# The last down projection taken segment by segment, and fewer waits ahead of the first up and down blocks, in a hybrid decoder layer on eight cores

### What does this kernel compute?

```python
D_MODEL, D_FF, FFN_CONV, EPS = 2048, 5632, 3, 1e-6

def rmsnorm(x, w):
    xf = x.astype(jnp.float32)
    r = lax.rsqrt(jnp.mean(xf * xf, axis=-1, keepdims=True) + EPS)
    return (xf * r).astype(x.dtype) * w

def hybrid_layer(h, seg_lens, states, params):
    ...
    h = h + jnp.concatenate([y_ssd, y_ml], axis=-1) @ w_out
    up = rmsnorm(h, norm2_w) @ w_up
    up, ffn_new = causal_dwconv(up, ffn_buf, ffn_conv_w, ffn_conv_b)
    gate, val = jnp.split(up, 2, axis=-1)
    h = h + (jax.nn.silu(gate) * val) @ w_down
    ...
    return h, new_states

def reference(...):
    ...
    y_prompt = rmsnorm(hp, final_norm_w)[:, N_META:]
    y_sample = rmsnorm(hs, final_norm_w)
```

### What was edited?

Three things. The down projection's first block takes PSUM banks 3 to 5 instead of 0 to 2 and waits for `gT` 42; `gT` 43 is waited for at the block's last step. The up projection's first block starts behind `hm` 15 and `xn2` 14; the sum `n2` is put between its steps 7 and 8, and `xn2` 15 is waited for at its last step. The last down block, 15, runs all 44 steps for one segment after the other instead of three segments at each step; the sums `nf` of segments 0 and 1 are put into the stream of the next segment, at its step 24. VectorE and ScalarE follow by segment, and `y` is computed and stored in 48 pieces, 128 x 384 each, in the order of the segments, instead of 16 of 128 x 1,152.

```diff
--- before.py
+++ after.py
@@ -489,10 +489,12 @@
                     m = e.matmul(bank(b)[:, 0:L], lhsT=o2k, rhs=sst[i % 2][:, 0:L], start=True, stop=True)
                 m.then_inc(s_pe, pe("nm_ps", i))
 
-            def chan_block(kind, k, w0, src, segs, b0, name):
+            def chan_block(kind, k, w0, src, segs, b0, name, before=None):
 
                 w = unit(kind, k)
                 for kc in range(KC):
+                    if before and kc in before:
+                        before[kc]()
                     for si, (o, n) in enumerate(segs):
                         m = e.matmul(bank(b0 + si)[:, 0:n], lhsT=w[:, kc * 128:kc * 128 + 128], rhs=src[:, kc, o:o + n], start=kc == 0, stop=kc == KC - 1)
                 m.then_inc(s_pe, pe("w_used", (kind, k)))
@@ -968,14 +970,17 @@
                 if j >= 2:
                     e.wait_ge(s_dve, at["hm", j - 2])
                 chan_block("p", 16 + j, 0, ygM, SEG_T, 3 * (j % 2), ("p2", j))
-            e.wait_ge(s_dve, at["acc2", 15])
-            for si, (o, n) in enumerate(SEG_T):
-                if si == 0:
-                    e.wait_ge(s_dve, at["hm", 14])
-                m = e.matmul(bank(si)[:, 0:n], lhsT=o2k, rhs=acc2[:, o:o + n], start=True, stop=True)
-            m.then_inc(s_pe, pe("n2"))
-
-            e.wait_ge(s_act, at["xn2", 15])
+            def n2_sum():
+                e.wait_ge(s_dve, at["acc2", 15])
+                for si, (o, n) in enumerate(SEG_T):
+                    m = e.matmul(bank(si)[:, 0:n], lhsT=o2k, rhs=acc2[:, o:o + n], start=True, stop=True)
+                m.then_inc(s_pe, pe("n2"))
+
+            def last_xn2():
+                e.wait_ge(s_act, at["xn2", 15])
+
+            e.wait_ge(s_dve, at["hm", 15])
+            e.wait_ge(s_act, at["xn2", 14])
             for j in range(44):
                 for gv in range(2):
                     b0 = 3 * ((gv + 1) % 2)
@@ -983,17 +988,28 @@
                         e.wait_ge(s_dve, at["up_in", j - 1, gv])
                     elif gv == 1:
                         e.wait_ge(s_act, at["r2"])
-                    chan_block("up", 2 * j + gv, 0, xn2, SEG_T, b0, ("up", j, gv))
-
-            e.wait_ge(s_dve, at["gT", 43])
-            for j in range(16):
-                b0 = 3 * (j % 2)
+                    chan_block("up", 2 * j + gv, 0, xn2, SEG_T, b0, ("up", j, gv), {8: n2_sum, 15: last_xn2} if (j, gv) == (0, 0) else None)
+
+            def nf_sum(si):
+                o, n = SEG_Y[si]
+                e.wait_ge(s_dve, at["accs", 15, si])
+                e.matmul(bank(3 + si)[:, 0:n], lhsT=o2k, rhs=accf[:, o:o + n], start=True, stop=True).then_inc(s_pe, pe("nf", si))
+
+            e.wait_ge(s_dve, at["gT", 42])
+            for j in range(15):
+                b0 = 3 * ((j + 1) % 2)
                 if j >= 2:
                     e.wait_ge(s_dve, at["h2", j - 2])
+                elif j == 1:
+                    e.wait_ge(s_dve, at["up_in", 43, 1])
+                else:
+                    e.wait_ge(s_dve, at["up_in", 43, 0])
                 for kc in range(44):
                     i = 44 * j + kc
                     if i % 16 == 0:
                         unit("dn", i // 16)
+                    if i == 43:
+                        e.wait_ge(s_dve, at["gT", 43])
                     w = ring[SLOT["dn", i // 16]]
                     for si, (o, n) in enumerate(SEG_Y):
                         m = e.matmul(bank(b0 + si)[:, 0:n], lhsT=w[:, (i % 16) * 128:(i % 16) * 128 + 128], rhs=gT[kc][:, o:o + n], start=kc == 0, stop=kc == 43)
@@ -1002,10 +1018,19 @@
                     elif kc == 43:
                         m.then_inc(s_pe, pe())
                 at["dn", j] = pe.n
-            e.wait_ge(s_dve, at["accf", 15])
+            e.wait_ge(s_dve, at["h2", 13])
             for si, (o, n) in enumerate(SEG_Y):
-                m = e.matmul(bank(si)[:, 0:n], lhsT=o2k, rhs=accf[:, o:o + n], start=True, stop=True)
-                m.then_inc(s_pe, pe("nf", si))
+                for kc in range(44):
+                    i = 660 + kc
+                    if si == 0 and i % 16 == 0:
+                        unit("dn", i // 16)
+                    if si and kc == 24:
+                        if si == 1:
+                            e.wait_ge(s_dve, at["h2", 14])
+                        nf_sum(si - 1)
+                    m = e.matmul(bank(si)[:, 0:n], lhsT=ring[SLOT["dn", i // 16]][:, (i % 16) * 128:(i % 16) * 128 + 128], rhs=gT[kc][:, o:o + n], start=kc == 0, stop=kc == 43)
+                m.then_inc(s_pe, pe("dn15", si))
+            nf_sum(2)
 
 
         def act_prog(e):
@@ -1354,17 +1379,28 @@
                 e.activation(out=caf[0][:, 0:CW2 - 2], in_=caf[0][:, 0:CW2 - 2], func=AF.Silu).then_inc(s_act, act("g_silu", j))
 
             e.activation(out=rsm[:, 0:1], in_=rsm[:, 1:2], func=AF.Exp).then_inc(s_act, act())
-            for j in range(16):
-                for si, (o, n) in enumerate(SEG_Y):
-                    e.wait_ge(s_dve, at["h2", j])
-                    if (j, si) != (0, 0):
-                        e.wait_ge(s_dve, at["accs", j if si else j - 1, (si - 1) % 3])
-                    e.activation(out=sqf, in_=h2[j][:, o:o + n], func=AF.Square).then_inc(s_act, act("sqf", j, si))
-            for si, (o, n) in enumerate(SEG_Y):
+            def sq_f(j, si):
+                o, n = SEG_Y[si]
+                e.wait_ge(s_dve, at["h2s", si] if j == 15 else at["h2", j])
+                if (j, si) != (0, 0):
+                    e.wait_ge(s_dve, at["accs", j if si else j - 1, (si - 1) % 3])
+                e.activation(out=sqf, in_=h2[j][:, o:o + n], func=AF.Square).then_inc(s_act, act("sqf", j, si))
+
+            def r_f(si):
+                o, n = SEG_Y[si]
                 e.wait_ge(s_pe, at["nf", si])
-                e.activation(out=accf[:, o:o + n], in_=bank(si)[:, 0:n], func=AF.Ln, bias=EPS).then_inc(s_act, act())
+                e.activation(out=accf[:, o:o + n], in_=bank(3 + si)[:, 0:n], func=AF.Ln, bias=EPS).then_inc(s_act, act())
                 own()
                 e.activation(out=accf[:, o:o + n], in_=accf[:, o:o + n], func=AF.Exp, scale=-0.5).then_inc(s_act, act("rf", si))
+            for j in range(15):
+                for si in range(3):
+                    sq_f(j, si)
+            sq_f(15, 0)
+            sq_f(15, 1)
+            r_f(0)
+            sq_f(15, 2)
+            r_f(1)
+            r_f(2)
 
 
         def dve_prog(e):
@@ -1892,11 +1928,11 @@
                 tt(gT[j][:, FT - 2:TY].rearrange("p (s t) -> p s t", t=8), caf[0][:, FT:CW2].rearrange("p (s t) -> p s t", t=10)[:, :, 0:8],
                    caf[1][:, FT:CW2].rearrange("p (s t) -> p s t", t=10)[:, :, 0:8], ALU.mult, "gT", j)
 
-            for j in range(16):
+            for j in range(15):
                 e.wait_ge(s_pe, at["dn", j])
                 e.wait_ge(s_h2[j % 4], at["h2_in", j])
                 for si, (o, n) in enumerate(SEG_Y):
-                    tt(h2[j][:, o:o + n], h2[j][:, o:o + n], bank(3 * (j % 2) + si)[:, 0:n], ALU.add, "h2", j)
+                    tt(h2[j][:, o:o + n], h2[j][:, o:o + n], bank(3 * ((j + 1) % 2) + si)[:, 0:n], ALU.add, "h2", j)
                 for si, (o, n) in enumerate(SEG_Y):
                     e.wait_ge(s_act, at["sqf", j, si])
                     own()
@@ -1904,10 +1940,27 @@
                         copy(accf[:, o:o + n], sqf, "accs", j, si)
                     else:
                         tt(accf[:, o:o + n], accf[:, o:o + n], sqf, ALU.add, "accs", j, si)
-                at["accf", j] = dve.n
-            e.wait_ge(s_act, at["rf", 2])
-            for j in range(16):
-                stt(h2[j], h2[j], fnw[:, j:j + 1], accf, ALU.mult, ALU.mult, "y", j)
+
+            def last_block(si):
+                o, n = SEG_Y[si]
+                e.wait_ge(s_pe, at["dn15", si])
+                tt(h2[15][:, o:o + n], h2[15][:, o:o + n], bank(si)[:, 0:n], ALU.add, "h2s", si)
+                e.wait_ge(s_act, at["sqf", 15, si])
+                own()
+                tt(accf[:, o:o + n], accf[:, o:o + n], sqf, ALU.add, "accs", 15, si)
+
+            def final(si, js):
+                o, n = SEG_Y[si]
+                e.wait_ge(s_act, at["rf", si])
+                for j in js:
+                    stt(h2[j][:, o:o + n], h2[j][:, o:o + n], fnw[:, j:j + 1], accf[:, o:o + n], ALU.mult, ALU.mult, "y", j, si)
+            e.wait_ge(s_h2[3], at["h2_in", 15])
+            last_block(0)
+            last_block(1)
+            final(0, range(16))
+            last_block(2)
+            for si in (1, 2):
+                final(si, range(16))
 
 
         def pool_prog(e):
@@ -2106,9 +2159,10 @@
                 if j >= 4:
                     e.wait_ge(s_dve, at["h2", j - 4])
                 e.dma_start(out=h2[j], in_=hms[j]).then_inc(s_h2[j % 4], n_h2[j % 4]("h2_in", j))
-            for j in range(16):
-                e.wait_ge(s_dve, at["y", j])
```

(5 more changed lines are left out.)

### Where does the old version spend its time?

One profiled execution on the slowest core, in us unless ns is written; L12 is line 12 of the kernel. 1 busy time (PEld: TensorE's weight loads), 2 busy tenths in 40 slices (PEclk: granted clock), 3 DMA queues, 4 the chain that ended last, 5 costly groups with the idle time before them and its releaser, 6 DMA issues.

```text
span 3030.1 us, 44907 instructions; the slowest of 8 cores (2998.8 to 3030.1 us)
## 1 busy us (share of the span) xinstructions
PE 2706.4 (89%) x16943; PEld 1562.7 (52%) x16943; DVE 1475.0 (49%) x1867; ACT 970.1 (32%) x1942; POOL 154.6 (5%) x298
## 2 busy tenths in 40 slices
PE   5998998999778899877858889899999999899995
PEld 5445565554345566544535545445555555466663
DVE  5553355654346665644435533355666666511113
ACT  2342333552235555423334332222233232200000
POOL 0000000000000000000000000000000000000000
PEclk9999998999889999999989999889999999999997
DMA  7242453448984434379898766533344443244444
GB/s 191 49 72 33 106 132 50 91 89 219 230 218 87 91 74 106 72 211 259 227 218 195 198 148 166 138 60 67 67 77 70 71 73 67 55 96 99 95 81 144
DMA packets 123618, 362.91 MB, mean 120 GB/s; under 512 B 32624, under 2 KB 49656, under 8 KB 112266
## 3 DMA queue, kind: packets, MB, share of 16 engines
q0 software_dynamic: 42048, 152.37, 30.5%
q1 hardware_dynamic: 70702, 188.76, 19.8%
q10 hardware_dynamic: 10656, 18.91, 2.2%
HBM read 417.88 MB, written 94.46 MB: 169 GB/s over the span
## 4 chain that ended last, share of the span: by engine, by line
PE 74%; DMA 12%; DVE 6%; issue 3%; ACT 2%; SPq 1%; DVEq 0%; ACTq 0%
PE ps L497 38%; PE ps L508 14%; PE ps L999 11%; DMA s_ssd<-arena 4%; DVE arena L1375 4%; PE ps L732 3%; DVE arena L1378 2%; PE ps L902 2%; DMA s_C<-arena 2%; DMA arena<-vsp 1%; DMA arena<-xpre 1%; DMA arena<-st_C 1%; DMA ogs<-arena 1%; DMA arena<-st_ssd 1%; DMA hms<-arena 1%
## 5 line engine op out<-in xcount | busy, mean ns | idle before, releaser
L497 PE MATMUL ps<-arena 128*128 128x512 bf16 (+3 forms) x6816 | 1150.0, 331 | 9.4 <-ACT arena L1334 5.8
L497 PEld LDWEIGHTS ps<-arena 128*128 128x128 bf16 x6816 | 578.6, 99 | 578.7 <-issue 99.6
L508 PE MATMUL ps<-arena 128*114 128x512 bf16 (+2 forms) x2784 | 652.3, 386 | 14.1 <-ACT arena L1064 8.2
L1378 DVE SCALAR_TENSOR_TENSOR arena<-arena,pps 128x1184 f32<-128x1184 f32 (+5 forms) x309 | 436.7, 1417 | 285.5 <-ACT arena L1352 82.0
L1375 DVE TENSOR_TENSOR arena<-arena 128x1024 bf16<-128x1024 f32 (+13 forms) x367 | 354.5, 987 | 269.7 <-ACT arena L1186 109.2
L508 PEld LDWEIGHTS ps<-arena 128*114 128x114 bf16 (+2 forms) x2784 | 359.6, 132 | 241.2 <-issue 31.8
L999 PE MATMUL ps<-arena 128*128 128x384 bf16 x2112 | 344.7, 327 | 8.2 <-DVE arena L1375 8.2
L1375 DVE TENSOR_TENSOR arena<-arena,ps 128x384 f32<-128x384 f32 (+4 forms) x185 | 158.1, 869 | 390.7 <-PE ps L999 261.8
L1922 POOL DMA_DIRECT2D arena<-wu x290 | 153.1, 529 | 2812.1 <-PE ps L497 1153.6
L1375 DVE TENSOR_TENSOR arena<-ps,arena 128x1026 f32<-128x1026 f32 (+3 forms) x224 | 174.4, 811 | 224.3 <-PE ps L497 97.5
L999 PEld LDWEIGHTS ps<-arena 128*128 128x128 bf16 x2112 | 207.0, 98 | 145.9 <-issue 9.9
(11 more groups left out here) (239 smaller groups left out, 1882.9 us busy)
## 6 DMA issues: line engine op xcount, KB each, us to landing
arena<-wu POOLq DMA_DIRECT2D x290, 512.0 KB, 5.5
arena<-st_ssd SPq DMA_DIRECT2D x16, 1024.0 KB, 7.0
s_ssd<-arena SPq DMA_DIRECT2D x16, 1024.0 KB, 10.6
arena<-st_C SPq DMA_DIRECT2D x16, 1024.0 KB, 7.4
s_C<-arena SPq DMA_DIRECT2D x16, 1024.0 KB, 9.3
arena<-xres SPq DMA_DIRECT2D x16, 577.0 KB, 10.0
h1s<-arena SPq DMA_DIRECT2D x16, 577.0 KB, 9.7
arena<-h1s SPq DMA_DIRECT2D x16, 577.0 KB, 7.1
```

Source lines behind the costliest of these rows:

```text
L497: m = e.matmul(bank(b0 + si)[:, 0:n], lhsT=w[:, kc * 128:kc * 128 + 128], rhs=src[:, kc, o:o + n], start=kc == 0, stop=kc == KC - 1)
L508: m = e.matmul(out[0:L, :], lhsT=src[:, kc, off:off + L], rhs=w[:, (kc % 4) * 512:(kc % 4) * 512 + 512], start=kc == 0, stop=kc == KC - 1)
L1378: return e.scalar_tensor_tensor(out=out, in0=a, scalar=s, in1=b, op0=op0, op1=op1).then_inc(s_dve, dve(*ev))
```

### What were the times without the change?

| | us |
|---|---|
| time, median of 3 runs (lowest to highest) | 3029.12 (3026.94 to 3029.41) |
| profiled execution, span of its slowest core (5) | 3030.1 |
| spans of the eight cores in it | 2998.8 to 3030.1 |
| TensorE busy on core 5 | 2706.4 (89%) |
| VectorE busy | 1475.0 (49%) |
| ScalarE busy | 970.1 (32%) |
| matmuls of the up projection's helper, L497 | 1150.0 |
| matmuls of the down projection, L999 | 344.7 |

### What was expected?

TensorE was taken to bound both touched stages, with the store of y setting the end; 8.2 (wait) + 1 (slow start) + 0 (up block) + 10 (end) = 19 us off 3029.1 gave 3010 us, range 3001 to 3019.

### What happened to the run time?

Faster: a run takes 0.79% less time than it did.

| | before | after |
|---|---|---|
| ratio after to before (95% interval) | | 0.9921 (0.9893 to 0.9948) |
| times that the ratio compares, us | 3026.94 to 3029.41 | 2998.2 and 3004.78 |
| profiled execution: slowest core, us | 3030.1 (core 5) | 3003.2 (core 1) |
| mean of the eight cores' spans, us | 3011.9 | 2994.2 |

The change is faster by 0.8%: 0.9921 of 3029.12 is 3005, 24 us less (16 to 32 by the interval). Two of the four runs of the new kernel (3241 and 3360 us, with a mean clock of 0.81 to 0.87 on all four cores of one die) and one of four of the kernel before (3303 us) fell into a slower state, and the ratio leaves them out.

A forecast was written before the change was run, and what follows sets the result against it.

The forecast's parts named there:

- The down blocks' start: First down block: waiting for block 42 of gT instead of the last removes TensorE's wait of 8.2 us.
- the slow clock behind it: First down block: the slow start behind the removed gap goes too, about 1 us.
- the later loads of h2: Down blocks: loads of h2 start no earlier, but are needed only a block (21 us) later.
- The first up block: Up projection: gain 0, as its second block still waits for ScalarE's logarithm, 16.29 us late behind the hms stores.
- the head start: End: the first store is issued some 4 to 5 us before TensorE's end, 17 us earlier than before.
- the price of small packets: End: 82 ns per packet of 1,536 bytes, so the stores take 31.5 us against 25.6, 6 us off the gain.
- the stores back to back: End: the stores of y follow each other without a break in both kernels.
- The two sums inside TensorE's stream: Last down block: the two norm sums now put into TensorE's stream cost 1.3 us.
- the prediction's own sum: Whole kernel: 8.2 + 1 + 10 = 19 us saved of 3029.1, giving 3010.
- Without a price for small packets: Stores at the end: if small packets cost nothing more, the kernel takes 3005 us.
- a tail that grows by 25 us: End, strongest way to slower: tail grows 25 us or more beyond the first parts' savings, for 3036; slower 0.02.
- stores at half the rate: End: 48 small stores at less than half the present rate, one cause of the 3036 us case; slower 0.02.

### Why was the prediction right, and where a term was wrong?

**The main cause.** The change is faster by 24 us (16 to 32) for two things that hold on all eight cores. TensorE no longer waits 8.2 us for the last block of gT between the up and the down blocks; and the end follows 25.6 us behind the last matmul of the down blocks instead of 39.6. With the first alone the kernel took 0.9951 of the time before, with the second alone 0.9947, with both and without the first up block's part 0.9932, and with that part alone 0.9999. The forecast was 3010 us (3001 to 3019) for 3029; 0.9921 gives 3005, on the forecast's side and in its range.

**The down blocks' start: mechanism right, term a little small.** The prediction took 8.2 us for the wait and 1 us for the slow clock behind it. Made alone, this part took 8.4 us off the gap and 2.0 us off the down blocks (345.4 to 343.4). TensorE's granted clock falls from 2.4 towards 1.2 GHz in such a gap (0.79 on average over it) and stays low in the first matmuls behind it: 0.93 over 25 us behind the gap, 1.00 without one. That the later loads of h2 would give nothing back was right: VectorE's first addition waited for TensorE, not for the load.

**The first up block: no gain, as forecast and for the reason given, but a likely loss that was not.** The forecast was no gain, as ScalarE's logarithm waits for the stores of hms and TensorE's second block needs the banks that it frees. TensorE started earlier and then waited 13.4 us (mean of the cores) instead of 4.7 for it. With the logarithm moved ahead of that wait, the stretch from VectorE's last addition to `hm` to the first down block became 12.0 us shorter and the kernel took 0.9909 of the time before. So a gain was there, behind a wait that the change left where it was. 10.8 of the 12.0 us are TensorE's waits (15.6 to 4.8), and the mean clock over the 70 us around that place rose from 0.89 to 0.98; what the moved logarithm would bring without the earlier start was not run.

The part seems to cost something as it stands. With the 8.4 us of the later gap added where the gap was removed, that stretch took 721.0 and 722.3 us in the two profiles with this part and 715.3 to 720.1 in the five without it (cores at full clock), and ScalarE waited 17.6 and 18.9 us for the stores of hms against 14.2 to 16.6. Single cores differ by more than 10 us, so the 4 us are likely and not shown. The load of the next unit of weights is issued 11 to 13 us behind that addition with this part, and 15 to 17 us without it, while the DMA engines are full (share 1.04 in the 15 us behind it, core 4 of after); that this is why remains a guess.

**The end: the head start right, the price of small packets wrong.** The prediction had the first store 17 us earlier relative to TensorE's end, and it was 17.4. It then took off 6 us for stores of 1,536-byte rows, from an estimate of 82 ns for each of 6144 packets; there are 6912. With only the stores cut in three, and all else as before, the end grew by 1.3 us: 62 ns for a packet of 1.37 KB, 352 GB/s for 370. The estimate came from packets of 1.4 KB in a stretch where another queue took more of the DMA engines' time (22.5% for 16.5%), at 75 ns for one; that such a time holds some waiting for the other traffic is likely and was not tested. By the Trainium skill ("DMA: Bandwidth & Descriptors", section "Why small descriptors are slow (HBM only)") each packet has about 3 cycles beside those of its 32-byte beats. An estimate from that page: 128 + 3 cycles for 4,096 bytes and 42.7 + 3 for a mean of 1,366 make 4.6% more time for the same bytes, which turns 25.6 us into 26.8. The trace of the kernel with smaller stores alone agrees, with 26.8 us.

**What else went into the end.** The head start of 17.4 us shrank to 14.5 between the slowest cores of the two profiles (39.7 to 25.2 us) and to 14.0 on the mean of all. The stores take 29.9 us from the first issue to the end instead of 27.0. In that lie some 1.3 us of packets, and about 2 us in which the queue is dry while VectorE takes up the last segment, where the prediction had the stores back to back. Y is made in 25.6 us (8.55 + 17.02) instead of 21.4, as 384 columns take 532 ns from start to start (17.02 us for 32) and 1,152 take 1335 (21.36 us for 16). That is 196.6 KB in 532 ns, 370 GB/s, just what the queue takes: VectorE's last piece of y now ends 2.8 us ahead of the kernel's end, where it was 7.1 us. The two sums inside TensorE's stream cost 1.3 us (343.4 to 344.7), as the prediction had it.

**The sum.** By stage the change saves 8.4 us of gap, 0.7 in the down blocks and 14.0 at the end, 23.1 us; and the stretch from the last addition to `hm` to the down blocks gives back some 4 of it. That is 19, the prediction's own sum, and the kernel with both parts and without the up part measured 20.5 less (16 to 25). The ratios of the two parts alone add up to 31 us (15 and 16), but with intervals of 9 to 20 and 7 to 26; it is the stage times that tell what each is worth. The measured 24 has a share of chance: the slowest core of the profile before was slowed by 26 us in the up projection (0.81 of full clock), where none was after, while the slowest core of after reached the end of `hm` at 1917.1 us and that of before at 1901.2. In the forecast the packets were 4.7 us too dear (6 for 1.3) and the clock 1 us too small, while the 2 us of the dry queue and the 4 us in the up part were left out. These misses nearly cancel, so that its 19 is met is in part luck.

Two of the prediction's side sums do not follow from its terms. Without a price for small packets it is 3029.1 - 8.2 - 1 - 17 + 1.3 = 3004 us, not 3005. And a tail that grows by 25 us beyond what the first parts save is 3054, not 3036; stores at half the rate, 25.6 us more, come to about 3030, as the 17 us of head start and the 8.2 + 1 - 1.3 of the rest nearly take them back.

### What carries over to other kernels?

Before taking a wait off one engine, look at what the next instruction of that engine waits for: an earlier start brought nothing here while a wait behind it, an activation put behind stores that it doesn't need, had its own date. At the end of a kernel count the time from the last matmul to the last store; running the last block segment by segment lets y and its stores start under the matmuls, and it then pays until VectorE or the queue is full. And take the price of a smaller packet from a full queue of that kind (62 ns here), not from a stretch in which it shares the engines (75 ns).

### What did the runs show of the hardware?

- A granted clock of 0.81 on two neighbouring cores, between the two levels of 1.2 and 2.4 GHz, for some 160 us of matmuls: on cores 4 and 5 in the profile of before and on cores 2 and 3 in that of the smaller stores, at the start of the up projection, on cores 2 and 3 in that of the end alone, at the start of the down blocks, and on no core of the other five profiles. It costs such a core 21 to 32 us, as much as this change is worth or more, and the time is that of the slowest core. What sets it off stays open. The Trainium skill ("TensorE: Matmul & The Clock Gate", "Part 1: The HAM clock gate (the "warmup" mystery)") tells of a current limiter that takes a whole die to 13/16 once three of its cores run dense matmuls and holds it while the load lasts. The level agrees (13/16 is 0.8125). The extent doesn't in these profiles: all four cores of the die ran such matmuls, two had 0.81 for 160 us and the others 1.00, and then all had 1.00. Here the measurement decides.
- Stores of 48 pieces moved within 5% as fast as those of 16: 352 and 370 GB/s (9.44 MB in 26.8 and 25.6 us).
- Cutting VectorE's 1,152 float32 columns in three made it 20% slower: 3 x 532 ns for 1335.
